# A mixer's split x laid out by token halves, and the output projection's rows loaded into the first half after two of four key products

## The chip, the cores and the metric

The kernel runs on all 8 cores of one Trainium2 chip. Every core executes the same program on its own rotation of the sequence and writes 128 of the 1024 tokens; no core waits for another. The metric is device time in microseconds (us) of the slowest core. All values are float32. Products that need full precision are made of three passes over high and low parts rounded to float32r (`product`, with `PASSES`).

## What is computed

One layer of a decoder trunk and a last norm, on x of 1024 tokens x 1024 features:

```
x = x + 0.5 * swiglu1(rmsnorm(x))                 # weights 1024x5632 and 2816x1024
x = x + mixer(rmsnorm(x))                         # attention, pooling and short convolution
x = x + 0.5 * swiglu2(rmsnorm(x))                 # weights 1024x5632 and 2816x1024
out = rmsnorm(x)

mixer(xn):  q, k, v, f, pool_in, cb, cc, ch = split(xn @ w_in)
            y = concat(forgetting_attention(q, k, v, f), pool(pool_in), conv(cb, cc, ch))
            return y @ w_out                      # w_out 1024x1024
swiglu(h):  gate, up = split(h @ w_in);  return (silu(gate) * up) @ w_out
```

Queries, pooling, convolution, the output projection and the second SwiGLU are needed only for a core's own 128 tokens; keys, values and the first SwiGLU are computed by every core for all 1024.

## The kernel before

**Stages.** The first SwiGLU (Strassen forms, line 1659, then the down products, `second_chunk`) takes some 705 us. Then the mixer scales x by the norm's gain and splits it into a high and a low part in the tile `xg` (`gain_hi` on ScalarE, `gain_lo` on VectorE). `xg` holds 64 KB of each partition as [part, feature chunk, token]: the first 32 KB are the high part of all 1024 tokens, the last 32 KB the low part. Out of it TensorE makes the first pair of keys (`columns_step`), sixteen value products (`value_part`), the core's own queries (`query_pair`) and the pooling and convolution inputs (`near_pair`). Then come the heads of the attention: `scores(h)`, `turn(h)` (transposes) and `weigh(h)` on TensorE, written out by hand as a list of calls, and among them four products for the keys of heads 4 to 7, `key_half(0)` to `key_half(3)`. Key products 0 and 1 read the tokens of the first half, 2 and 3 those of the second half (`tokens(i // 2)`). The semaphore `key_ready` counts 2 after the first pair of keys, 4 after `key_half(1)` and 6 after `key_half(3)`. After them nothing reads `xg` any more.

**The output projection.** `output(i, half)` multiplies the mixed heads by `out_w[i]`, four tiles of 1 MB that hold all rows of w_out and lie in the first 32 KB of `xg`. They are loaded by SP (line 553), behind `sp.wait_ge(key_ready, 6)` on line 551. `output_done` counts 1 after `output(0, 1)`, 2 after `output(1, 1)`, 3 after `output(2, 1)`; `mixed_ready` counts 2 after the last one.

**The second SwiGLU.** Its 33 weights of 1 MB each are numbered n = 0 to 32: 11 gate and 11 up columns, 11 down rows (`pair_kind`). The first two are loaded early (line 467, in `load`). The 31 late ones go to a ring of ten raw buffers (`raw2`), with this wait ahead of each (late = n - 2):

```
elif late >= 0:
    sp.wait_ge(key_ready, 6)
    used = late - LATE2 + 1
    if used == 4:
        sp.wait_ge(mixed_ready, 2)
    else:
        wait(sp, output_done, used)
```

Late weights 0 to 5 thus wait only for the last key product; 6 to 9 go to the places of `out_w` and wait for the outputs, one after the other; from the tenth on each waits until VectorE has split the weight that had its buffer. SP is one queue, in the order: mixer weights, two early weights, the four `out_w`, 31 late weights, half of the output.

Each weight goes through ScalarE (`split2_hi`, line 602, high part) and VectorE (line 991, low part) into a ring of five tiles (`RING2`), then TensorE multiplies. Per group c TensorE runs gate(c), `turn2(c-1)` (two transposes, line 1969, the marks by which groups are told apart below), up(c) and down(c-1). ScalarE, in order, does `sigmoid2(c)`, then `hidden2_hi(c-1)`, and a `split2_hi(n + 5)` after each of the three steps; so weight 30 is split ahead of sigmoid 9.

Of the kernel before, what the change touches and what calls it, by code (L numbers as in the profile page):

```python
# [21 lines left out]
F32R = mybir.dt.float32r  # L22
# [5 lines left out]
P = 128  # L28
D = 1024
T = 1024  # L30
KD = D // P
NT = T // P
BANK = 512
F = 2816
PAIR = 2 * P
# [12 lines left out]
HALO = WINDOWS[-1]  # L48
TAPS = 3
OWN = T - P  # L50
NEAR = HALO + P
# [3 lines left out]
HI, LO = 0, 1  # L55
# [48 lines left out]
def pair_kind(n):  # L104

    for g in range(GROUPS):
        if n == gate_pair(g):
            return "gate", g
        if n == gate_pair(g) + 1:
            return "up", g  # L110
        if n == down_pair(g):
            return "down", g


def trunk(nc, xt_in, w1_in, w1_out, wm_in, wm_out, w_pool, w2_in, w2_out, vectors, inv_in,
          key_mask, gain_in, out):
    with ExitStack() as ctx:
        def sem(name):
            return ctx.enter_context(nc.semaphore(name))
# [3 lines left out]
        def at(offset, name, shape, dt):  # L123
            size = 4
            for n in shape[1:]:
                size *= n
            assert offset + size <= SBUF_END, (name, offset + size - SBUF_END)
            return nc.alloc_sbuf_tensor_at(name, shape, dt, offset=offset)

        def keep(name, shape, dt):  # L130
            size = 4
            for n in shape[1:]:
                size *= n
            offset = place[0]
            place[0] += (size + 31) // 32 * 32
            return at(offset, name, shape, dt)
# [3 lines left out]
        xt = keep("xt", [P, KD, T], F32)  # L140
# [4 lines left out]
        vec = keep("vec", [P, V_ALL], F32)  # L145
# [18 lines left out]
        a0 = place[0]  # L164
# [1 line left out]
        at_h0 = at_c + KD * VALF * 8  # L166
        at_h1 = at_h0 + 16 * KB
        at_tmp = at_h1 + 16 * KB
        xg = at(a0, "xg", [P, 2, KD, T], F32R)
        w_a = at(at_a, "w_a", [P, 2, KD, PAIR], F32R)  # L170
        w_b = at(at_b, "w_b", [P, 2, KD, PAIR], F32R)
        w_c = at(at_c, "w_c", [P, 2, KD, PAIR], F32R)
# [60 lines left out]
        ps = ctx.enter_context(nc.psum_tensor("ps", [P, 8, BANK], F32))  # L233
# [4 lines left out]
        def f32(ap):  # L238
            return ap.bitcast(F32)
# [4 lines left out]
        def near_banks(name):  # L244


            bank = 6 if name == "pool" else 2
            return ps[:, bank:bank + 2, 0:2 * NEAR].rearrange("p c (x t) -> p c x t", x=2)
# [4 lines left out]
        def own_taken_at(name):  # L253
            return OWN_UNITS.index(name) + 1
# [4 lines left out]
        def value_bank(m):  # L259
            return (4, 5, 0, 1)[m % 4] if m < 2 * NT - 2 else m % 2 + 6  # L260
# [55 lines left out]
        xg_hi, xg_split = sem("xg_hi"), sem("xg_split")  # L316
# [6 lines left out]
        key_ready, key_taken = sem("key_ready"), sem("key_taken")  # L323
# [40 lines left out]
        def tokens(half):  # L364
            return slice(half * BANK, (half + 1) * BANK)
# [65 lines left out]
        def head_rows(b):  # L431

            return slice(HD * b, HD * b + HD), slice(HD - HD * b, 2 * HD - HD * b)
# [12 lines left out]
        def _(sp):  # L446
# [62 lines left out]
            def load_ffn(base, n, w_in, w_out):  # L509
                kind, g = pair_kind(n)  # L510
                if kind == "down":
                    load(base + n, rows(w_out, 2 * g), 2)
                else:
                    load(base + n, columns(w_in, g * PAIR + (F if kind == "up" else 0)), KD)
# [33 lines left out]
                load_mix(n)  # L548
            for n in range(EARLY2):
                load_ffn(N_FFN2, n, w2_in, w2_out)  # L550
            sp.wait_ge(key_ready, 6)
            for i, chunk in enumerate(OUT_CHUNKS):
                sp.dma_start(out_w[i][:, :, :], rows(wm_out, chunk)).then_inc(out_w_loaded[i], 16)
            for n in range(EARLY2, 3 * GROUPS):
# [45 lines left out]
        def _(act):  # L600
# [3 lines left out]
            def scaled(dst, src, scale):  # L604
                return act.activation(dst, src, ACT.Identity, scale=scale)
# [5 lines left out]

            def gain_hi(k, v):
                act.wait_ge(x_updated, k + 1)
                scaled(xg[:, HI, k, :], xt[:, k, :], vec[:, v + k:v + k + 1]).then_inc(xg_hi, 1)

            def load_table(function):

# [147 lines left out]
            for k in range(PH, KD):  # L765
                gain_hi(k, V_MIX)
# [189 lines left out]
            for n in range(3 * GROUPS):  # L956
                kind, c = pair_kind(n)
# [17 lines left out]
        def _(dve):  # L975
# [17 lines left out]
            def scaled_lo(dst, value, scale, hi):  # L993
                return dve.scalar_tensor_tensor(out=dst, in0=value, scalar=scale, in1=f32(hi),  # L994
                                                op0=ALU.mult, op1=ALU.subtract)
# [4 lines left out]

            def gain_lo(k, v):
                dve.wait_ge(xg_hi, k + 1)
                scaled_lo(xg[:, LO, k, :], xt[:, k, :], vec[:, v + k:v + k + 1],
                          xg[:, HI, k, :]).then_inc(xg_split, 1)

            def sum_square(k):
                dve.wait_ge(square_ready, k + 1)
# [232 lines left out]
            for k in range(PH, KD + 1):  # L1240
                if k < KD:
                    update(k)
                if k > PH:
                    dve.wait_ge(x_updated, k)
                    gain_lo(k - 1, V_MIX)
# [70 lines left out]
            for b in range(2):  # L1316
                own, _ = head_rows(b)
# [12 lines left out]
            sums, width = [u], 1  # L1330
# [16 lines left out]
            for g in range(len(WINDOWS)):  # L1347
                rows, c = slice((g % 2) * HD, (g % 2 + 1) * HD), g // 2
# [200 lines left out]
            for n in range(3 * GROUPS):  # L1549
                kind, c = pair_kind(n)  # L1550
# [27 lines left out]
        def _(pe):  # L1578
            def product(dst, w_of, x_of, ks, last=True, first=True):

                ks = list(ks)
                for k in ks:
                    for a, b in PASSES:
                        ins = pe.matmul(dst, w_of(a, k), x_of(b, k),  # L1584
                                        start=first and k == ks[0] and (a, b) == PASSES[0],
                                        stop=last and k == ks[-1] and (a, b) == PASSES[-1])
                return ins

            def columns_step(slot, w, chunk, k, halves=range(2)):
                for half in halves:  # L1590
                    ins = product(ps[:, 2 * slot + half, :],
                                  lambda a, _: w[:, a, k, chunk * P:(chunk + 1) * P],
                                  lambda b, _: xg[:, b, k, tokens(half)], (k,),
                                  first=k == 0, last=k == KD - 1)
                return ins

# [96 lines left out]
            for k in range(KD):  # L1693
                pe.wait_ge(squared, k + 1)
                for c in range(NT // 2):
                    ins = pe.matmul(ps[:, 4 + c, 0:2], squares[0][:, k, c * P:(c + 1) * P], ones2[:, :],  # L1696
                                    start=k == 0, stop=k == KD - 1)
# [42 lines left out]
            def value_part(m):  # L1740
                c, bank = m % NT, value_bank(m)
                w, n, width = (w_vf, N_VF, VALF) if m < NT else (w_c, N_V0, PAIR)
                if c == 0:
                    pe.wait_ge(weights_split, n + 1)
                if m >= 2 * NT - 2:
                    pe.wait_ge(decay_summed, 1)
                elif m >= 4:
                    pe.wait_ge(value_taken, m - 3)
                elif m < 2:
                    pe.wait_ge(xown_taken, 1)  # L1750
                else:
                    pe.wait_ge(key_taken, 1)
                product(ps[:, bank, 0:width], lambda b, k: xg[:, b, k, c * P:(c + 1) * P],
                        lambda a, k: w[:, a, k, :], range(KD)).then_inc(value_ready, 1)

            def query_pair(n):
                pe.wait_ge(weights_split, (N_Q0, N_Q1)[n] + 1)
                pe.wait_ge(key_taken, 2)
                product(ps[:, 2, n * PAIR:(n + 1) * PAIR], lambda b, k: xg[:, b, k, OWN:],
                        lambda a, k: w_a[:, a, k, :], range(KD)).then_inc(own_ready, 1)  # L1760

            def turn_queries():
# [6 lines left out]
            def near_pair(name, n):  # L1769
                pe.wait_ge(weights_split, n + 1)  # L1770
                pe.wait_ge(key_taken, 2)
                if name == "pool":
                    pe.wait_ge(r_rows_ready, 1)
                else:
                    pe.wait_ge(own_taken, own_taken_at(name) - 1)
                for i in range(2):
                    feats = slice(i * P, (i + 1) * P)
                    for k in range(KD):

                        pe.matmul(near_banks(name)[:, i, :, :], w_a[:, HI, k, feats],  # L1780
                                  xg[:, :, k, OWN - HALO:], start=k == 0, stop=False)
                        ins = pe.matmul(near_banks(name)[:, i, HI, :], w_a[:, LO, k, feats],
                                        xg[:, HI, k, OWN - HALO:], start=False, stop=k == KD - 1)
                ins.then_inc(own_ready, 1)


            for m in range(4):
                value_part(m)
# [61 lines left out]
            def key_half(i):  # L1850
                if i == 0:
                    pe.wait_ge(weights_split, N_K1 + 1)
                    pe.wait_ge(value_taken, 2 * NT)
                else:
                    pe.wait_ge(key_taken, 2 + i)
                product(ps[:, 6, :], lambda a, k: w_a[:, a, k, i % 2 * P:(i % 2 + 1) * P],
                        lambda b, k: xg[:, b, k, tokens(i // 2)], range(KD)).then_inc(key_ready, 1)

            def turn(h):
                pe.wait_ge(exp_done, h + 1)  # L1860
# [185 lines left out]
```

## Time and profile before

| | us |
|---|---|
| median of 3 runs (984.6 to 985.51) | 985.48 |
| the profiled execution, slowest core | 984.6 |
| its span on core 4, first to last instruction | 982.7 |
| spans of the eight cores | 973.2 to 982.7 |
| TensorE busy, core 4 | 950.4 |
| VectorE busy | 606.6 |
| ScalarE busy | 385.0 |
| data read from HBM by core 4 | 116.13 MB |

The page of the profile cuts the span into 40 slices of 24.6 us. TensorE is busy in nine tenths or more of nearly all; the DMA strip reads `0` in the 34th slice (811 to 836 us), `99999` in the five behind it, to 958 us, and `0` in the last. A busy share near one says only that an engine had an instruction in work; which wait ended last in a stage is read from the timelines and from the chain of waits, and the stage that the change touches begins at 815 us.

### The profile page before, as it was taken

What the parts mean: (1) busy time and instruction counts of PE and PEld (TensorE: products, weight loads), DVE (VectorE), ACT (ScalarE), POOL (GpSimd) and SP (SyncE); (2) the same over time, 40 slices, a digit from 0 to 9 for tenths busy, and PEclk for the clock granted to TensorE, in tenths of its full rate; (3) what the DMA queues carried; (4) which work ended last, traced back from release to release, by engine and by line L of the source; (5) the groups of instructions that cost most, each with busy time, mean ns of one, the idle gap of its engine ahead of it and who ended that gap; (6) DMA issues with size and microseconds to landing.
All of it is one profiled execution on the core that took longest, in us unless ns stands there. A gap on an engine that the chain in (4) does not pass through costs nothing.

```text
span 982.7 us, 11847 instructions; the slowest of 8 cores (973.2 to 982.7 us)
## 1 busy us (share of the span) xinstructions
PE 950.4 (97%) x4746; PEld 804.8 (82%) x4746; DVE 606.6 (62%) x801; ACT 385.0 (39%) x508; POOL 18.1 (2%) x28
## 2 busy tenths in 40 slices
PE   7997999999999999999999999999999999999986
PEld 6786888888888888887788888888889998678875
DVE  2798656657657666665333355433545866988775
ACT  4453332332332323323232326233334624686563
POOL 0400000000000000000000000000200000000000
PEclk7899999999999999999999999999999999999998
DMA  8302123123222321314898534440303420999990
GB/s 243 100 1 65 65 87 128 43 86 102 70 86 65 107 86 46 126 43 129 232 316 259 179 129 150 155 145 22 94 4 114 141 86 2 304 295 287 308 311 36
DMA packets 80199, 128.96 MB, mean 131 GB/s; under 512 B 3376, under 2 KB 58736, under 8 KB 80144
## 3 DMA queue, kind: packets, MB, share of 16 engines
q1 hardware_dynamic: 79648, 127.21, 42.0%
q8 instruction: 38, 0.62, 0.3%
q0 software_dynamic: 352, 0.73, 0.2%
q10 hardware_dynamic: 144, 0.26, 0.1%
q14 instruction: 17, 0.14, 0.0%
HBM read 116.13 MB, written 12.06 MB: 130 GB/s over the span
## 4 chain that ended last, share of the span: by engine, by line
PE 77%; DMA 10%; DVE 7%; ACT 2%; issue 2%; SPq 2%; ACTq 0%; DVEq 0%
PE ps L1659 37%; PE ps L1584 36%; DMA raw<-in_w_in 7%; DMA raw<-in_w_out 2%; DVE x_form L991 1%; PE ps L1780 1%; SPq L467 1%; DVE xt L1042 1%; DVE xt L1062 1%; PE ps L1696 1%; DMA hid_raw<-hid_rows 1%; DMA xt<-in_xt 1%; ACT x_form L602 1%; DVE w_cols L991 1%; DVE xt L985 1%
## 5 line engine op out<-in xcount | busy, mean ns | idle before, releaser
L1659 PE MATMUL ps<-x_form,w_forms 128*128 128x512 f32 x1680 | 382.9, 390 | 5.0 <-DVE xt L988 4.2
L1659 PEld LDWEIGHTS ps<-x_form,w_forms 128*128 128x128 f32 x1680 | 316.1, 188 | 71.8 <-DVE w_forms L991 5.8
L1584 PE MATMUL ps<-hid,w_forms 128*128 128x512 f32 x1056 | 241.4, 391 | 2.0 <-DVE xt L988 2.0
L1584 PEld LDWEIGHTS ps<-hid,w_forms 128*128 128x128 f32 x1056 | 199.3, 189 | 43.9 <-DVE xt L988 2.4
L602 ACT ACTIVATE w_forms<-w_sums 128x512 fp32r<-128x512 f32 x124 | 75.5, 624 | 198.5 <-DVE w_sums L1062 164.0
L991 DVE TENSOR_TENSOR hid<-hid_raw,hid 128x1024 fp32r<-128x1024 f32 x44 | 53.9, 1225 | 111.4 <-ACT hid L602 111.4
L988 DVE TENSOR_TENSOR xt<-ps,xt 128x512 f32<-128x512 f32 x100 | 68.8, 688 | 62.0 <-PE ps L1659 62.0
L991 DVE TENSOR_TENSOR w_forms<-w_sums,w_forms 128x512 fp32r<-128x512 f32 x124 | 84.6, 683 | 24.5 <-ACT w_forms L602 24.3
L602 ACT ACTIVATE hid<-hid_raw 128x1024 fp32r<-128x1024 f32 x44 | 46.5, 1058 | 122.1 <-PE ps L1584 122.1
L1584 PE MATMUL ps<-w_cols,xg 128*128 128x256 f32 x528 | 67.2, 284 | 0.5 <-DVE xg L994 0.5
L1584 PEld LDWEIGHTS ps<-w_cols,xg 128*128 128x128 f32 x528 | 65.3, 191 | 1.7 <-issue 0.7
L985 DVE TENSOR_TENSOR xt<-xt 128x1536 f32<-128x1536 f32 x20 | 35.1, 1756 | 34.5 <-ACT xt L691 34.4
L991 DVE TENSOR_TENSOR w_cols<-raw,w_cols 128x2048 fp32r<-128x2048 f32 x22 | 50.2, 2285 | 7.4 <-ACT w_cols L602 7.4
L602 ACT ACTIVATE w_cols<-raw 128x2048 fp32r<-128x2048 f32 x22 | 42.0, 1916 | 27.4 <-DMA raw<-in_w_in 23.8
L602 ACT ACTIVATE w_forms<-raw 128x512 fp32r<-128x512 f32 x60 | 37.5, 627 | 35.2 <-PE ps L1659 33.4
L1584 PE MATMUL ps<-xg,w_a 128*128 128x512 f32 x192 | 45.3, 392 | 0.0
L1584 PE MATMUL ps<-w_rows,hid_t 128*128 128x512 f32 x132 | 35.6, 422 | 7.5 <-DVE hid_t L991 7.5
L1584 PEld LDWEIGHTS ps<-xg,w_a 128*128 128x128 f32 x192 | 35.6, 188 | 7.3
L991 DVE TENSOR_TENSOR w_forms<-raw,w_forms 128x512 fp32r<-128x512 f32 x60 | 41.0, 683 | 0.0
L1584 PEld LDWEIGHTS ps<-w_rows,hid_t 128*128 128x128 f32 x132 | 25.8, 202 | 13.9 <-issue 8.5
L985 DVE TENSOR_TENSOR xt<-ps,xt 128x512 f32<-128x512 f32 x24 | 16.3, 689 | 28.0 <-ACT xt L686 19.1
L602 ACT ACTIVATE xt<-ps 128x512 f32<-128x512 f32 x20 | 11.9, 597 | 41.9 <-PE ps L1659 41.9
(196 smaller groups left out, 889.2 us busy)
## 6 DMA issues: line engine op xcount, KB each, us to landing
raw<-in_w_in SPq DMA_DIRECT2D x44, 1024.0 KB, 10.7
hid_raw<-hid_rows SPq DMA_DIRECT2D x44, 512.0 KB, 4.6
hid_rows<-xt SPq DMA_DIRECT2D x11, 1024.0 KB, 11.3
w_sums<-in_w_out SPq DMA_DIRECT2D x44, 256.0 KB, 5.1
raw<-in_w_out SPq DMA_DIRECT2D x11, 1024.0 KB, 15.4
raw<-in_wm_in SPq DMA_DIRECT2D x9, 1024.0 KB, 5.8
xt<-in_xt SPq DMA_DIRECT2D x16, 256.0 KB, 9.8
xt<-in_xt SPq DMA_DIRECT2D x8, 512.0 KB, 12.1
```

What stands on the lines that cost most here:

```text
L467: sp.dma_start(dst.rearrange("p (c f) -> p c f", c=chunks), src).then_inc(loaded, 16)
L602: return act.activation(dst, src, ACT.Copy)
L985: return dve.tensor_tensor(out=dst, in0=a, in1=b, op=ALU.mult)
L988: return dve.tensor_tensor(out=dst, in0=a, in1=b, op=ALU.add)
L991: return dve.tensor_tensor(out=dst, in0=value, in1=f32(hi), op=ALU.subtract)
L1042: dve.scalar_tensor_tensor(out=xt[:, k, tokens(half)], in0=xt[:, k, tokens(half)], scalar=vec[:, V_NORM1 + k:V_NORM1 + k + 1], in1=ps[:, N ...
L1062: return dve.tensor_tensor(out=dst, in0=a, in1=b, op=ALU.subtract)
L1584: ins = pe.matmul(dst, w_of(a, k), x_of(b, k), start=first and k == ks[0] and (a, b) == PASSES[0], stop=last and k == ks[-1] and (a, b) == ...
L1659: ins = pe.matmul(dst, w_forms[:, s % RING, a, k, :], x_forms[i][:, b, k, :], start=i in (P1, P6, P5, P7) and k == 0 and (a, b) == PASSES[ ...
L1696: ins = pe.matmul(ps[:, 4 + c, 0:2], squares[0][:, k, c * P:(c + 1) * P], ones2[:, :], start=k == 0, stop=k == KD - 1)
L1780: pe.matmul(near_banks(name)[:, i, :, :], w_a[:, HI, k, feats], xg[:, :, k, OWN - HALO:], start=k == 0, stop=False)
```

## The change

The tile `xg` gets another dimension in front: [token half, part, feature chunk, 512 tokens]. Its first 32 KB now hold high and low part of the first 512 tokens, its last 32 KB those of the others. All who write or read it follow. With that, `key_half(1)` is the last reader of the first 32 KB, and SP's wait ahead of the four `out_w` loads goes from `key_ready` 6 to 4. The wait of the late weights stays at 6. Number, kind, shape and order of the instructions are the same on every engine; SP's queue has the same DMAs in the same order.

```
-        xg = at(a0, "xg", [P, 2, KD, T], F32R)
+        xg = at(a0, "xg", [P, 2, 2, KD, BANK], F32R)
...
-            sp.wait_ge(key_ready, 6)
+            sp.wait_ge(key_ready, 4)
             for i, chunk in enumerate(OUT_CHUNKS):
                 sp.dma_start(out_w[i][:, :, :], rows(wm_out, chunk)).then_inc(out_w_loaded[i], 16)
...
-                scaled(xg[:, HI, k, :], xt[:, k, :], vec[:, v + k:v + k + 1]).then_inc(xg_hi, 1)
+                scaled(xg[:, :, HI, k, :], xt[:, k, :].rearrange("p (h t) -> p h t", h=2),
+                       vec[:, v + k:v + k + 1]).then_inc(xg_hi, 1)
...
-                scaled_lo(xg[:, LO, k, :], xt[:, k, :], vec[:, v + k:v + k + 1],
-                          xg[:, HI, k, :]).then_inc(xg_split, 1)
+                scaled_lo(xg[:, :, LO, k, :], xt[:, k, :].rearrange("p (h t) -> p h t", h=2),
+                          vec[:, v + k:v + k + 1], xg[:, :, HI, k, :]).then_inc(xg_split, 1)
...
-                                  lambda b, _: xg[:, b, k, tokens(half)], (k,),
+                                  lambda b, _: xg[:, half, b, k, :], (k,),
...
-                product(ps[:, bank, 0:width], lambda b, k: xg[:, b, k, c * P:(c + 1) * P],
+                product(ps[:, bank, 0:width], lambda b, k: xg[:, c // 4, b, k, c % 4 * P:(c % 4 + 1) * P],
...
-                product(ps[:, 2, n * PAIR:(n + 1) * PAIR], lambda b, k: xg[:, b, k, OWN:],
+                product(ps[:, 2, n * PAIR:(n + 1) * PAIR], lambda b, k: xg[:, 1, b, k, BANK - P:],
...
-                                  xg[:, :, k, OWN - HALO:], start=k == 0, stop=False)
+                                  xg[:, 1, :, k, BANK - NEAR:], start=k == 0, stop=False)
...
-                        lambda b, k: xg[:, b, k, tokens(i // 2)], range(KD)).then_inc(key_ready, 1)
+                        lambda b, k: xg[:, i // 2, b, k, :], range(KD)).then_inc(key_ready, 1)
```

## Rows read from the trace of the kernel before

**Rows 1.** The page's first line, and the span and clock of core 2.

```profile
span 982.7 us, 11847 instructions; the slowest of 8 cores (973.2 to 982.7 us)
...
core 2: 982.5 us, clock 0.983
```

**Rows 2.** Stretches, core 4: length; PE, PEld, DVE, ACT, POOL busy; clock, DMA share, GB/s.

```profile
815.00:833.00 18.00, 18.00 (x98) 15.42 (x97) 11.95 (x23) 7.50 (x15) 0.00 (x0) 1.00 0.00 1
...
850.00:867.00 17.00, 15.96 (x62) 8.66 (x60) 15.66 (x23) 12.54 (x13) 0.00 (x0) 1.00 0.98 294
867.00:902.00 35.00, 35.00 (x259) 33.31 (x260) 29.80 (x35) 25.93 (x30) 0.00 (x0) 1.00 1.00 296
902.00:954.00 52.00, 46.34 (x315) 42.52 (x314) 39.93 (x30) 31.22 (x25) 0.00 (x0) 0.97 1.00 298
954.00:983.00 29.00, 19.23 (x114) 16.71 (x112) 15.95 (x22) 12.20 (x17) 0.00 (x0) 0.88 0.22 86
```

**Rows 3.** The chain that ended last, core 4: start, length, what.

```profile
809.39 5.47 PE ps L1584 x24
...
827.18 5.50 PE ps L1584 x24
...
939.60 16.02 DMA raw<-in_w_in
...
957.52 0.45 ACT sig L946
```

**Rows 4.** Waits of SP's queue, core 4: us in total, times, longest.

```profile
SPq L553 <- PE ps L1584: 34.0, 1, 34.0
```

**Rows 5.** Timeline of SP, core 4: start, length, what it issues.

```profile
832.70 3.23 SPq L553 DMA_DIRECT2D out_w<-in_wm_out  x4
835.98 11.16 SPq L467 DMA_DIRECT2D raw<-in_w_in  x2
```

**Rows 6.** Timeline of TensorE, core 4: outputs, two `turn2` marks, an up product, a wait, the tenth mark.

```profile
848.00 3.60 PE L1890 MATMUL ps<-out_w,y 128*128 128x512 f32 x8
...
853.36 3.60 PE L1890 MATMUL ps<-out_w,y 128*128 128x512 f32 x8
...
857.74 7.03 PE L1890 MATMUL ps<-out_w,y 128*128 128x512 f32 x16
...
875.99 0.38 PE L1969 MATMUL ps<-ident,hid 128*128 128x128 f32 x2
...
901.97 0.38 PE L1969 MATMUL ps<-ident,hid 128*128 128x128 f32 x2
...
953.90 3.12 PE L1584 MATMUL ps<-w_cols,xg 128*128 128x256 f32 x24
...
958.85 4.58 PE L1584 MATMUL ps<-w_rows,hid_t 128*128 128x512 f32 x12 [1.84 <-DVE hid_t L991]
...
966.07 0.38 PE L1969 MATMUL ps<-ident,hid 128*128 128x128 f32 x2
```

**Rows 7.** Timeline of TensorE, core 2: first and tenth `turn2` mark.

```profile
877.47 0.38 PE L1969 MATMUL ps<-ident,hid 128*128 128x128 f32 x2
...
965.89 0.38 PE L1969 MATMUL ps<-ident,hid 128*128 128x128 f32 x2
```

**Rows 8.** Timeline of TensorE, core 0: first and seventh `turn2` mark.

```profile
871.04 0.38 PE L1969 MATMUL ps<-ident,hid 128*128 128x128 f32 x2
...
923.16 0.38 PE L1969 MATMUL ps<-ident,hid 128*128 128x128 f32 x2
```

**Rows 9.** Timeline of ScalarE, core 4: splits of weights 4 and 32, begun when they landed.

```profile
862.75 1.92 ACT L602 ACTIVATE w_rows<-raw 128x2048 fp32r<-128x2048 f32 x1 [0.60 <-DMA raw<-in_w_out]
...
960.74 1.91 ACT L602 ACTIVATE w_rows<-raw 128x2048 fp32r<-128x2048 f32 x1 [0.57 <-DMA raw<-in_w_out]
```

**Rows 10.** The writes of `xg` on core 4, 700 to 800 us: ns min/median/max, first and last start.

```profile
L605 ACT ACTIVATE xg<-xt,vec x4: 1152/1155/1157, 702.1 to 708.1; 128x1024 fp32r<-128x1024 f32 x4
...
L994 DVE SCALAR_TENSOR_TENSOR xg<-xt,vec,xg x4: 1273/1279/1287, 703.4 to 709.4; 128x1024 fp32r<-128x1024 f32 x4
```

More of the change, by code:

```diff
@@ L1780, in near_pair @@
                         pe.matmul(near_banks(name)[:, i, :, :], w_a[:, HI, k, feats],
-                                  xg[:, :, k, OWN - HALO:], start=k == 0, stop=False)
+                                  xg[:, 1, :, k, BANK - NEAR:], start=k == 0, stop=False)
                         ins = pe.matmul(near_banks(name)[:, i, HI, :], w_a[:, LO, k, feats],
-                                        xg[:, HI, k, OWN - HALO:], start=False, stop=k == KD - 1)
+                                        xg[:, 1, HI, k, BANK - NEAR:], start=False, stop=k == KD - 1)
                 ins.then_inc(own_ready, 1)
```

## The prediction

> **What bounds the kernel now.** I began with the spans of the cores: core 4 is the slowest at 982.7 us and core 2 follows with 982.5 [rows 1], so both have to be followed. The stretches of core 4 come next [rows 2]. From 815 to 833 us the 16 DMA engines do nothing (share 0.00, 1 GB/s) while TensorE is busy throughout. From 850 to 954 us it is the other way round: the DMA engines are busy all the time at 294 to 298 GB/s, and TensorE, full between 867 and 902 (35.00 of 35.00), falls to 46.34 of 52.00 us after 902. The reader should see a stream that starts late, then never stops, and that TensorE catches up with at 902.
>
> The chain of waits names the same thing [rows 3]: in its last part stands the load of an up weight, 16.02 us from issue to landing at 955.62, then its split and the sigmoid behind it at 957.52. TensorE's down product waits 1.84 us at 958.85 [rows 6] for what hangs on that sigmoid. So a weight stands in front of ScalarE's queue, and the sigmoid, the transposed hidden values and TensorE follow it.
>
> How fast is each side? TensorE when it is not starved: from the first to the seventh `turn2` mark core 0 takes 923.16 - 871.04 = 52.12 us for six groups [rows 8], 8.69 us a group; core 4 takes 901.97 - 875.99 = 25.98 us for three [rows 6], 8.66. I take 8.69, the longer observation. Starved, core 4 takes 966.07 - 901.97 = 64.10 us for six, 10.68 a group. The stream: weight 4 lands at 862.7 and weight 32 at 960.7 [rows 9], 28 loads of 1 MB in 98.0 us, 3.50 us each and 10.5 us for a group's three. The stream sets the pace from 902 on, and its own start is set by SP: it waits 34.0 us at line 553 [rows 4] until the last key product is done, and issues the four `out_w` at 832.70, the first late weight at 835.98 [rows 5].
>
> **The change, part by part.** *The wait.* Key product 1 ends at 809.39 + 5.47 = 814.86, key product 3 at 827.18 + 5.50 = 832.68 [rows 3]. The four loads of `out_w` move forward by 17.8 us. SP has stood at this wait since 832.7 - 34.0 = 798.7, so it is ready to issue. Behind the four in its queue stand only the late weights, which wait for `key_ready` 6 as before; nothing else is held by the new wait.
>
> *Do the four fit into the hole?* Four loads at 3.50 are 14.0 us. The stream also needs a start. Before, from 832.7 to the landing of weight 4 at 862.7 [rows 9] it moved four `out_w`, three weights and the 0.5 MB of the final gain that GpSimd asks for at the same time: 7.5 loads, 26.3 us of 30.0, which leaves 3.7 us of start. 3.7 + 14.0 = 17.7 us, just inside 17.8. Were a remainder left over, the late weights would join the stream without a pause, so the shift stays near 14.0 us. Its lower bound, if the eight cores together got only three loads through in the gap, is 10.5.
>
> *The late weights.* They start at 832.7 with nothing ahead of them, so each lands four loads earlier: 14.0 us. Weight 32 would land at 946.7 instead of 960.7.
>
> *What is late next on SP.* Late weights 6 to 9 go to the places of `out_w` and wait for outputs that do not move: they end at 848.00 + 3.60 = 851.6, 853.36 + 3.60 = 857.0, then the third pair at the middle of the sixteen, about 861.3, and the last at 864.8 [rows 6]. TensorE comes to them without waiting for `out_w` before as well. Unhindered, late weight 9 would be through at 832.7 + 3.7 + 10.5 x 3.5 = 873.2 (ten weights and the gain). Issued at 864.8 into an empty queue it is through by 864.8 + 3.7 + 3.5 = 872.0. So these waits should cost nothing, and if the queue does run dry at each of the four, at most some 2 us each. From late weight 10 on, the splits that free buffers run at TensorE's pace, three in 8.69 us, faster than the stream's 10.5.
>
> *The start of the second SwiGLU.* ScalarE waits 0.60 us for weight 4 before its split at 862.75 [rows 9]. That goes, but VectorE's splits and the last output at 864.8 hold the next step. I count 0, with a bound of 1 us of gain.
>
> *TensorE unstarved.* The first mark stays, nine groups take 9 x 8.69 = 78.2 us, and the end follows the tenth mark by 982.5 - 965.89 = 16.6 us on core 2 and 982.7 - 966.07 = 16.6 us on core 4 [rows 1, 6, 7].
> Core 4: 875.99 + 78.2 + 16.6 = 970.8. Core 2: 877.47 + 78.2 + 16.6 = 972.3. Core 2 is the slowest now, and the gain against 982.7 is 10.4 us, not the 14.0 of the stream. The groups after 902 also lose the spells at a lower clock (granted 0.97, then 0.88, against 1.00 before [rows 2]); that is inside the 8.69, which was taken at full clock.
>
> *Does the stream stay ahead?* It is tightest at weight 30, which ScalarE splits ahead of sigmoid 9. On core 4 the ninth mark would stand at 875.99 + 8 x 8.69 = 945.5. The up product behind it takes 3.1 us [rows 6], to 948.6. The down product then needs what lies between the start of the sigmoid at 957.52 and 958.85, 1.3 us [rows 3, 6], so the sigmoid has to start by 947.3 and, with the 1.9 us of a split ahead of it [rows 9], weight 30 must be there by 945.4. It lands at 955.6 - 14.0 = 941.6: 3.8 us to spare. Core 2 says the same: its tenth mark, paced by the stream, would be at 965.89 - 14.0 = 951.9 [rows 7], paced by TensorE at 955.7. Beyond these 3.8, every microsecond that the stream loses is a microsecond of time.
>
> *The layout.* Eight writes of `xg` on ScalarE (1155 ns) and eight on VectorE (1279 ns) [rows 10] write two pieces of 512 in place of one of 1024. Both ends of the price: 0, since it is the same number of elements, or each as long again, where the four late ones on VectorE add 5.1 us. I take 0, the end that count, kind and size of the work are nearest to; the other end would still leave half of the gain. The readers take the same blocks from other addresses, and the two parts that `near_pair` reads together stand apart before and after. 0, and the rival below for the other end.
>
> The sum is -10.4 us against the profiled execution's 984.6: 974.2. That execution was 0.9 below the median of 985.48, and I can't tell which of the two the next runs resemble; I give 974.5.
>
> **Rivals.** *The stream still sets the end.* For it: only 3.8 us of room, and four waits on outputs that now come due near the time when the queue would run dry. Against: late weight 9 works out in time. If each of the four costs 2 us, 8 less 3.8 leaves 4.2, so 978.7; at half of that some 976.6. The end would again follow a weight in the chain. The Trainium skill, page SBUF — State Buffer, section on the DMA setup-cost knee, says that every transfer has about 2 us that do not scale with its bytes and that show wherever transfers do not overlap. Estimated by that page, four such pauses are 8 us and the time 978.7. The start of 3.7 us worked out above points the same way: a pause in this stream is no small one.
>
> *The loads do not help* (no change): it would need the stream not to be the cause, or SP to arrive late at the wait. The 1.84 us wait behind a DMA and the 34.0 us at line 553 speak against it. 984.6.
>
> *Slower.* The products from 705 to 833 us, some 128 us of TensorE, read `xg`. If the new addresses make them slower, everything behind moves, the stream's start too. At 8.1% the 10.4 us are gone; at 10% it is +12.8 - 10.4, or 987. Against it: each operand is a run of 128 to 512 neighbouring elements in a partition, as before. The place to see it is the time at which key product 3 ends.
>
> **How the numbers follow.** Forecast, TensorE unstarved: 0.77, with its own range 971.5 (1 us gained at the start, and a better execution by 1.7) to 976. The stream still sets the end: 0.17, 976 to 979. No change 0.03, slower 0.03. A measurement of this kernel can tell about 0.2% from no change, 2 us. The first two cases both clear that: faster 0.94, same 0.03, slower 0.03. The range takes in the forecast and the first rival: 971.5 to 979.
>
> **What would show it.** Right: the four `out_w` issued near 815 and the DMA engines busy from there; the first late weight near 832.7; the ten `turn2` marks 8.7 us apart to the end with TensorE at full clock; the tenth near 955.7 on core 2; no DMA in the last part of the chain. First rival: groups of over 9 us after 902 and ScalarE idle ahead of splits because of a load. Slower: key product 3 later than 833 us. The prediction is wrong if the stream's last weight lands at 946 or so and the marks still stand over 9 us apart, or if core 2's first mark moves.

## The result, and the profile after

Four runs of the changed kernel took 973.77 to 975.28 us, median 973.93; before it was 985.5. The ratio is 0.9889 with a 95% interval of 0.9869 to 0.9908: faster by 1.1%. Forecast were 974.5 us and a range of 971.5 to 979. The profiled execution is the 975.28 one. (In some executions some cores run at a lower clock for the whole execution; ratios and times below leave such executions out, and where a trace has such cores only the others are read, unless the text says all eight.)

The page's first line and the spans of cores 2 and 5, which answer to [rows 1]:

```profile
span 973.4 us, 11847 instructions; the slowest of 8 cores (966.1 to 973.4 us)
...
core 2: 969.7 us, clock 0.984
...
core 5: 973.4 us, clock 0.982
```

Core 5 is the slowest now. Its stretches, with the columns of [rows 2]:

```profile
815.00:833.00 18.00, 18.00 (x99) 15.41 (x98) 12.23 (x25) 7.32 (x14) 0.00 (x0) 1.00 0.70 232
833.00:850.00 17.00, 15.96 (x102) 13.61 (x101) 13.50 (x28) 9.78 (x20) 0.57 (x1) 1.00 0.67 198
850.00:867.00 17.00, 17.00 (x65) 9.43 (x63) 16.32 (x24) 13.35 (x14) 0.00 (x0) 1.00 1.03 327
867.00:902.00 35.00, 34.04 (x247) 31.57 (x246) 31.02 (x38) 27.40 (x35) 0.00 (x0) 1.00 0.99 300
902.00:954.00 52.00, 52.00 (x373) 48.89 (x372) 47.38 (x37) 38.33 (x30) 0.00 (x0) 1.00 0.87 265
```

The empty stretch from 815 to 833 us now moves 232 GB/s, and TensorE is as full in it as before (18.00 of 18.00). From 902 to 954 us TensorE is full and at full clock (52.00 of 52.00), where it was 46.34 at 0.97. The DMA engines are at 0.87 there, where they were at 1.00, but not because the stream runs slower: on this core their share is 0.99 from 902 to 946 us, and the last weight has landed at 950.3. The stream now ends before TensorE needs its end.

The timeline of TensorE on core 5, to be held against [rows 6, 7, 8]. The lines are the outputs, the first, fourth and tenth `turn2` mark, and the down product ahead of the tenth:

```profile
850.71 3.60 PE L1891 MATMUL ps<-out_w,y 128*128 128x512 f32 x8
856.07 3.60 PE L1891 MATMUL ps<-out_w,y 128*128 128x512 f32 x8
860.45 7.03 PE L1891 MATMUL ps<-out_w,y 128*128 128x512 f32 x16
...
878.62 0.38 PE L1970 MATMUL ps<-ident,hid 128*128 128x128 f32 x2
...
904.60 0.38 PE L1970 MATMUL ps<-ident,hid 128*128 128x128 f32 x2
...
951.08 2.96 PE L1585 MATMUL ps<-w_rows,hid_t 128*128 128x512 f32 x12
...
956.69 0.38 PE L1970 MATMUL ps<-ident,hid 128*128 128x128 f32 x2
```

Nine groups take 956.69 - 878.62 = 78.07 us, 8.67 each, and the down product has no wait in front of it. This distance from first to tenth mark ("the marks" below) is the quantity to read in this case, since it can be taken on every core and holds neither the scatter of the cores' starts nor the clock of earlier stages. Before it was 84.3 to 90.1 us, after it is the same on all eight cores:

```
first to tenth mark, us   core 0   1      2      3      4      5      6      7
before                    84.28  87.73  88.42  87.04  90.08  86.47  86.25  88.62
the changed kernel        78.07  78.07  78.07  78.07  78.07  78.07  78.07  78.07
```

SP on core 4, whose key product 3 ends at the same time in both traces (832.7), answers to [rows 5]:

```profile
832.74 0.99 SPq L467 DMA_DIRECT2D raw<-in_w_in  x2
833.77 1.36 SPq L467 DMA_DIRECT2D raw<-in_w_out  x1
...
928.16 6.96 SPq L467 DMA_DIRECT2D raw<-in_w_out  x2
```

Its last two issues, weights 31 and 32, began at 943.14 before and begin at 928.16 now, 15.0 us earlier. What the stream has gained is better read from a landing, that of weight 32, the last one. On core 4 before, and then after:

```profile
L467 SPq DMA_DIRECT2D raw<-in_w_out x1: 952/952/952, 948.5 to 948.5; - x1
DMA to landing us min/median/max: 12.2/12.2/12.2
```

```profile
L467 SPq DMA_DIRECT2D raw<-in_w_out x1: 1008/1008/1008, 934.1 to 934.1; - x1
DMA to landing us min/median/max: 12.9/12.9/12.9
```

It lands at 947.0 instead of 960.7, 13.7 us earlier. Core 4 is not typical. Counted on each core from the end of its key product 3, weight 32 landed after 123.4 to 128.5 us before (mean 126.6) and lands after 113.3 to 117.6 us now (mean 114.6). That is 12.0 us earlier on average, and 10.2 on core 2.

The waits of SP's queue on core 5 show what came in the place of the 34.0 us of [rows 4]:

```profile
SPq L553 <- PE ps L1585: 16.2, 1, 16.2
SPq L467 <- PE ps L1585: 14.7, 1, 14.7
SPq L281 <- PE ps L1891: 10.0, 3, 4.9
...
SPq L462 <- PE ps L1891: 3.0, 1, 3.0
```

One long wait has become two (for key product 1 and, behind the four loads, for key product 3), and there are 13.0 us of waits for the outputs that the trace of before did not have. The DMA engines do not pause for them: they are busy 1.03 and 0.99 of the two stretches in which these waits fall, and when late weights 6 to 9 are issued, one to three earlier loads are still under way on each of the eight cores.

The last part of the chain of waits on core 5, against [rows 3]:

```profile
939.73 8.42 PE ps L1585 x60
948.37 8.48 PE ps L1585 x60
957.08 4.25 PE ps L1585 x30
961.55 4.15 PE ps L1585 x18
```

From 869.60 to 965.70 us it is TensorE's products, group after group, with no DMA in it. By line, DMA has 1% of the whole chain, before 10%.

### The profile page after: what moved, and what is told of

The parts are those of the page before. It is cut to its first block, busy times and chain, and to the rows that moved or that the text cites. A ratio compares the mean times of both kernels' runs of the same rounds, so it can differ in the third digit from the quotient of the medians.

```text
span 973.4 us, 11847 instructions; the slowest of 8 cores (966.1 to 973.4 us)
## 1 busy us (share of the span) xinstructions
PE 946.7 (97%) x4746; PEld 802.9 (82%) x4746; DVE 606.1 (62%) x801; ACT 385.2 (40%) x508; POOL 18.1 (2%) x28
## 4 chain that ended last, share of the span: by engine, by line
PE 48%; DVE 3%; DMA 1%; issue 1%; ACT 0%; SPq 0%
PE ps L1585 44%; PE ps L1781 1%; DMA hid_raw<-hid_rows 1%; DVE w_cols L992 1%; DVE pt L992 1%; PE ps L1845 0%; PE ps L1783 0%; DVE minus_max L1414 0%; PE ps L1866 0%; PE ps L1970 0%; DVE hid L992 0%; PE ps L1847 0%; DVE y_parts L986 0%; SPq L495 0%; PE ps L1883 0%
## 5 line engine op out<-in xcount | busy, mean ns | idle before, releaser
L602 ACT ACTIVATE w_cols<-raw 128x2048 fp32r<-128x2048 f32 x22 | 42.0, 1918 | 12.6 <-PE ps L1585 10.3
L1585 PE MATMUL ps<-w_rows,hid_t 128*128 128x512 f32 x132 | 32.3, 393 | 0.0
## 6 DMA issues: line engine op xcount, KB each, us to landing
xt<-in_xt SPq DMA_DIRECT2D x16, 256.0 KB, 10.2
```

What stands on the lines that cost most here:

```text
L602: return act.activation(dst, src, ACT.Copy)
L1585: ins = pe.matmul(dst, w_of(a, k), x_of(b, k), start=first and k == ks[0] and (a, b) == PASSES[0], stop=last and k == ks[-1] and (a, b) == ...
```

## The experiments

**The layout alone.** SP's wait goes back to 6, the layout stays.

```
-            sp.wait_ge(key_ready, 4)
+            sp.wait_ge(key_ready, 6)
```

> The token-half layout of xg, with SP's wait back at key_ready 6. My theory: the layout costs nothing and the whole gain comes from the earlier loads; the time is that of before, 985.5 +- 1, key product 3 ends where it did relative to key product 1 (17.8 us) and the writes of xg stay at 1155 and 1279 ns. Rival 1, the layout is a price that the gain hides: above 986.5. Rival 2, the layout itself speeds something up: below 984.

Ratio to the kernel before 0.999 (0.9975 to 1.0006): no difference. The writes of `xg` on core 3 of that run, against [rows 10]:

```profile
L605 ACT ACTIVATE xg<-xt,vec x4: 1155/1156/1156, 702.8 to 708.8; 128x1024 fp32r<-128x1024 f32 x4
```

```profile
L995 DVE SCALAR_TENSOR_TENSOR xg<-xt,vec,xg x4: 1273/1280/1285, 704.0 to 710.1; 128x1024 fp32r<-128x1024 f32 x4
```

Their medians are the same to 1 ns. Key product 3 ends 833.37 - 815.54 = 17.83 us after key product 1 (17.82 before). The marks are 82.8 to 87.4 us, so the stream still paces them. The rival of a hidden price (above 986.5, a ratio of 1.001) lies outside the interval. The rival of a gain (below 984, or 0.9985) lies just inside it; against that one speak the writes and the key products, which take what they took. The layout costs nothing that these runs can show, and it is not what makes the change faster.

**One, two or three of the four loads early.** The wait for 6 stands inside the loop, ahead of load 1 (shown), 2 or 3.

```
             sp.wait_ge(key_ready, 4)
             for i, chunk in enumerate(OUT_CHUNKS):
+                if i == 1:
+                    sp.wait_ge(key_ready, 6)
                 sp.dma_start(out_w[i][:, :, :], rows(wm_out, chunk)).then_inc(out_w_loaded[i], 16)
```

> One of the four out_w loads is issued at key_ready 4, three at key_ready 6. My theory (the stream sets the end until it has gained 10.2 us or so, then TensorE does): the stream moves by 3.5 us, all of it seen: 982.0. Rival (the stream still paces the end with all four, each load giving a quarter of the measured 11.6 us): 982.6. Rival (what counts is that the outputs' weights are there early, not the stream): no change against before.

> Two of the four out_w loads early. My theory: the stream moves by 7.0 us, all of it seen: 978.5. Rival, a quarter each: 979.7.

> Three of the four out_w loads early. My theory: the stream moves by 10.5 us, which just reaches TensorE's own pace: 974 to 975.3, within 1.3 us of all four. Rival, a quarter each: 976.8, 2.9 above all four.

One early: 0.9957 (0.9936 to 0.9977), which is 981.3 of 985.5. It rules out the rival in which the stream does not matter, and tells 982.0 from 982.6 not at all. Two early: 0.9927 (0.9895 to 0.9958), 978.3; the time makes no choice between the two expectations of 978.5 and 979.7 either. The marks of these traces do, all taken on one chip:

```
first to tenth mark, us   cores read                             mean
layout alone              82.82 to 87.40, all eight              84.94
one early                 79.18  80.44  82.13  82.25             81.00
two early                 78.07  78.07  78.07  79.02 79.31 80.32 78.81
three early, first run    78.07 to 78.08, all eight              78.07
```

With a quarter of the gain from each load the means would be 83.2, 81.5 and 79.8. They fall by 3.9, 2.2 and 0.7 instead: the first load counts in full, and with two early three of six cores already run at TensorE's own pace. The three other cores are those on which weight 30 comes too late. By the prediction's working it is due 8 x 8.67 + 3.1 - 1.3 - 1.9 us after the first mark; it lands 0.8, 1.1 and 2.1 us later than that, and the marks are 0.95, 1.24 and 2.25 us longer than 78.07.

The first measurement of three early gave marks but no time to compare, so it was run again beside the changed kernel itself:

> Three of four out_w loads early, once more beside all four on one chip, since the first measurement of it was disturbed on some cores in every run. My theory, and the 78.07 us for nine groups that all eight cores showed in the trace of the first measurement: three are enough, the time is within 0.3% of all four. Rival, each load gives a quarter: 2.9 us or 0.3% above all four.

> The changed kernel itself on the same chip, as the level for the run with three: 0.989 of the kernel before.

Three early 0.9912 (0.9895 to 0.9928), all four 0.9892 (0.9875 to 0.9908). The 0.2% or 2 us between them lie inside my 0.3%, though nearer to the rival's 2.9 than I had expected with three (at most 1.3), and the intervals overlap. The marks decide again. With three early six cores show 78.07, core 0 shows 78.57 and core 6 80.31. The slowest core of that execution, core 3, is one of the six: its first mark stands at 880.05, so it is late by its start and not by the stream. Core 6 shows the stream at work, in the last marks and in ScalarE's splits ahead of them:

```profile
937.31 0.38 PE L1972 MATMUL ps<-ident,hid 128*128 128x128 f32 x2
946.43 0.38 PE L1972 MATMUL ps<-ident,hid 128*128 128x128 f32 x2
956.90 0.38 PE L1972 MATMUL ps<-ident,hid 128*128 128x128 f32 x2
```

```profile
945.16 1.92 ACT L604 ACTIVATE w_cols<-raw 128x2048 fp32r<-128x2048 f32 x1 [1.98 <-DMA raw<-in_w_in]
948.07 1.92 ACT L604 ACTIVATE w_cols<-raw 128x2048 fp32r<-128x2048 f32 x1 [0.98 <-DMA raw<-in_w_in]
```

The last two groups take 9.12 and 10.47 us, and weights 29 and 30 make ScalarE wait. By the working of the prediction weight 30 would be due here at 876.59 (first mark) + 8 x 8.67 + 3.1 - 1.3 - 1.9 = 945.9; it landed at 948.0, 2.1 late, and the core lost 80.31 - 78.07 = 2.24. So a load less early shows up, microsecond for microsecond, only where the room is used up. The three cores with two early above and core 0 here (0.4 late, 0.50 lost) agree.

**A shorter stream, with the early start and without.** From the eleventh late weight on only half of each weight is loaded; the rest of the buffer keeps older values. The first of the two runs is the changed kernel with this edit, the second the kernel before.

```
-                sp.dma_start(dst.rearrange("p (c f) -> p c f", c=chunks), src).then_inc(loaded, 16)
+                dst = dst.rearrange("p (c f) -> p c f", c=chunks)
+                if late >= RAW2:
+                    dst, src = dst[:, 0:chunks // 2, :], src[:, 0:chunks // 2, :]
+                sp.dma_start(dst, src).then_inc(loaded, 16)
```

> The changed kernel, but from the eleventh late weight on only half of each weight is loaded (half of its chunks; the other half of the buffer keeps older values): 21 loads of 0.5 MB, a stream shorter by 36 us. My theory: TensorE paces the second SwiGLU, so this gives nothing: 973.9 +- 0.6, marks 8.69 us apart. Rival, the stream still sets the end: below 972.

> The kernel before with the same shortened stream: late start, four out_w at key_ready 6. My theory: with the stream short enough the late start costs nothing, and it reaches the changed kernel's time, 974 to 974.8. Rival, out_w being late holds the outputs or the start of the second SwiGLU as well: 976 or more.

Changed kernel: 972.88 and 973.47 us, ratio to before 0.9897 (0.9866 to 0.9927), marks 78.07, as without the edit. One of the two times lies 0.4 us below the expected 973.3 to 974.5, none below the rival's 972. 36 us less of stream give it nothing that can be seen. Kernel before: 973.69 to 974.07 us, ratio 0.9904 (0.9882 to 0.9927), marks 78.07 us on every core. With the wait at 6 and the old layout it is as fast as the changed kernel, once the stream is short. Its stretches on core 2:

```profile
815.00:833.00 18.00, 18.00 (x98) 15.41 (x97) 11.76 (x22) 7.32 (x14) 0.00 (x0) 1.00 0.00 1
...
902.00:954.00 52.00, 52.00 (x373) 48.89 (x373) 47.39 (x37) 37.23 (x30) 0.00 (x0) 1.00 0.37 117
```

The DMA engines still do nothing from 815 to 833 us, and it does not matter. The late start therefore cost time through the stream's length alone: neither the outputs nor the start of the second SwiGLU wait for `out_w`. The traces agree: from the end of key product 3 to the first mark it is 43.2 to 43.3 us on every core of the kernel before and of the changed one.

**Less work for TensorE.** The gate, up and down products of the second SwiGLU run two of three passes and leave the low part of the weights out; first in the changed kernel, then in the kernel before. `product` gets an argument for the passes; the gate and up products are shown, the down product gets the same.

```
...
                                   lambda a, _: w[:, a, k, :], (k,),
-                                  first=k == 0, last=k == KD - 1)
+                                  first=k == 0, last=k == KD - 1, passes=PASSES[1:])
...
```

> The changed kernel with two of three passes in the gate, up and down products of the second SwiGLU (the low part of the weights is left out of the products): TensorE needs some 5.8 us a group. My theory: the stream, 3.8 us behind TensorE's pace in the changed kernel, or VectorE at some 8.0 us a group, takes over at once: 965 to 971, and ScalarE idles ahead of splits because of loads. Rival, the stream has much room: 950 or less.

> The kernel before with the same two passes: the stream sets the end, TensorE's saving shows only in the last 17 us: 981 to 984, some 14 us above the changed kernel with two passes. Rival, the difference between the two stays at 11.6 us or less.

Changed kernel: 967.18 and 967.58 us, 0.9838 (0.9808 to 0.9868), inside the expected 965 to 971. A third of the group's products is gone, some 26 us in all, and 5 to 7 come through. In its trace the first group takes 6.5 us and most of the next ones 7.8 to 7.9, with VectorE busy 33.12 of 35.00 us from 867 to 902. The marks are 71.9 to 75.9 us. The clock has a part in this: with pauses between its products TensorE is granted 0.95 from 867 to 902 us and 0.93 from 902 to 954 on core 3, where with all passes it had 1.00. Towards the end ScalarE, here on core 3, waits for the stream again:

```profile
939.48 1.91 ACT L602 ACTIVATE w_cols<-raw 128x2048 fp32r<-128x2048 f32 x1 [2.86 <-DMA raw<-in_w_in]
942.23 1.91 ACT L602 ACTIVATE w_cols<-raw 128x2048 fp32r<-128x2048 f32 x1 [0.84 <-DMA raw<-in_w_in]
```

Kernel before: 980.89 us, marks 85.4 to 88.6 us, much as without the edit. The distance between the two kernels is some 13.5 us, but the 980.89 is one run and gives no interval, so the time alone does not exclude the rival of 11.6 or less. The marks are firmer. Over the eight cores they average 86.5 and 73.9 us with two passes, 12.6 apart. With all passes the two kernels are 9.3 apart (87.4 and 78.07), and the run of the layout alone, on the chip of this pair, is 6.9 above 78.07. With TensorE's work made shorter, more of the stream's shift comes through.

## Why the prediction was right, and where it was off

*The shift of the stream* was put at 14.0 us from four loads of 3.50. On core 4, where the 3.50 was read, weight 32 landed at 947.0 (forecast 946.7), 13.7 us earlier. Over the eight cores the shift was 12.0 on average and 10.2 on core 2, so as a figure for every core the term was 2 us too large. Why the other cores gained less was not tested. It did not reach the time: before TensorE's own pace was met, the marks could fall by 6.2 to 12.0 us by core, 9.3 on average.

*TensorE takes over.* Nine groups at 8.69 us were forecast as 78.2 us; all eight cores show 78.07. This term sets the time, and it was right in size and in cause. The forecast rested on core 0's six unstarved groups in the trace of before. That the stream has stopped setting the end is shown from both sides: a stream shorter by 36 us changes nothing, less work for TensorE brings the stream back.

*The waits on outputs* were expected to cost nothing. They came, 13.0 us in SP's queue on core 5 and more on core 4, and no pause in the stream followed. On core 4 late weight 9 was issued at 864.90, with one load still under way, and landed at 872.2, forecast 872.0. The first rival (four pauses of 2 us, 978.7) needed an empty queue at these four issues, and on no core was it empty.

*The fit into the hole* was reckoned as 17.7 us for the four loads, 3.7 of them for the start. From the first issue to the landing of the fourth it took 13.9 to 17.7 us on the eight cores, 17.3 on core 5 (817.59 to 834.9), so they fit on every core and the queue is empty when the late weights are issued. What core 5 moved from 815 to 840 us, in steps of 0.625 us:

```profile
GB/s 0 0 0 0 0 0 0 72 184 315 406 354 301 210 308 282 315 229 295 302 249 380 400 400 400 419 419 380 66 26 26 0 0 0 0 0 21 170 300 367
```

The first bytes move some 2 us after the issue, and again some 2 us after that of the late weights at 835.40. On core 5, whose key product 3 ends 2.7 us later than core 4's, this is why only 198 GB/s move at a share of 0.67 from 833 to 850 us. The stretch behind it has 327 GB/s, and the end does not show it.

*The room of 3.8 us* was the right size for most cores and not for core 2. The same working, with each core's own first mark and the landing of weight 30, gives 3.0 to 5.4 us in the changed kernel on seven cores, and 4.7 on core 4. On core 2 it gives 0.4: the load is issued at 926.2 and lands 17.7 us later, at 943.9, and is due at 944.2.

```profile
L467 SPq DMA_DIRECT2D raw<-in_w_in x1: 3784/3784/3784, 926.2 to 926.2; - x1
DMA to landing us min/median/max: 17.7/17.7/17.7
```

The prediction gave core 2 the same 3.8, with the stream's 14.0 in it. So it is in part luck that all eight cores show 78.07: another half microsecond less of shift would have shown on this core.

*The start* was wrong in who is slowest. I carried core 2's first mark over unchanged at 877.47, and named its moving as a sign of being wrong. It did move, to 874.96, and core 5's stands at 878.62. The change did not do that: core 2's key product 3 ended at 834.19 before and ends at 831.70 now, and its first mark follows 43.3 us later both times. The slowest core is the one that enters the second SwiGLU last in that execution, and the sign was badly chosen. 878.62 + 78.07 + 16.7 gives the 973.4 of the page, forecast 972.3. So the term that decides the last microsecond is the scatter of the first marks, 871.3 to 878.6 us, and the profiled pair alone (984.6 and 975.28, a difference of 9.3) understates the 11.6 between the medians. That 974.5 came so near to 973.9 is to this extent luck; the 78.2 us of the nine groups are not.

*The layout* was put at 0 and measured 0.999 (0.9975 to 1.0006) of before, with the median writes alike to 1 ns. *The clock*: 0.97 in the late groups became 1.00, as reckoned in the 8.69.

## What to carry to other kernels

Where a long stream of loads paces the end of a kernel, look for the idle stretch of the DMA engines in front of it and for what keeps the first load of the stream out of it. Here it was the place of a buffer, and laying a tile out in the order in which its readers finish freed half of it 17.8 us sooner, at no cost that could be measured. A load moved forward is worth its length only until the next engine takes over, so work out that engine's own pace from groups that are not starved, and stop there. Against three early, the fourth load was worth nothing on six of eight cores in the execution read, and 0.5 and 2.2 us on the other two. Work the room out for every core: one core's figure of 3.8 us hid another's 0.4.

## What had not been expected of the hardware

SP's queue itself can hold the issue of a load while loads ahead are not through. Behind the four `out_w` and the first late weight, none of them landed, the issue of the second late weight took 10.65 us before (it is most of the 11.16 in [rows 5]); with the queue empty at 832.74 the first two took 0.99 us together and the third 1.36. A long stay of SP at a load can thus be a full queue and not a semaphore.
